# A hybrid decoder step on one core: initial states and last adds on VectorE, plain products in two halves of 64 columns

## The chip, the cores and the metric

The kernel runs on one core of a Trainium2 chip. The metric is the time of one launch in device microseconds. One core has TensorE (PE; its weight loads are listed as PEld), VectorE (DVE), ScalarE (ACT), GpSimd (POOL) and SyncE (SP, which here issues nearly all the DMAs). All arithmetic is in fp32 or in its form for TensorE, fp32r.

## The reference

One layer of a decoder for a prompt of 256 tokens and 8 samples of 4 tokens, 288 tokens in all. The input is normed and multiplied by w_in into queries, keys, values and `u`. Queries, keys and values go through attention with a window of 128, `u` through a state space layer:

```python
z = rmsnorm(x, p['attn_norm_g']) @ p['w_in']
q, k, v, u = split_projection(z)
...
bu = jnp.einsum('ntgh,gph->ntgp', uf.astype(jnp.complex64), B_bar)
h0 = lax.complex(h0_re.astype(jnp.float32), h0_im.astype(jnp.float32))
bu = bu.at[:, 0].add(A_bar * h0)
_, h = lax.associative_scan(ssm_combine, (a, bu), axis=1)
y = jnp.real(jnp.einsum('ntgp,ghp->ntgh', h, C)) + D_skip * uf
...
g = jax.nn.gelu(y_ssm)
ssm_out = g * jax.nn.sigmoid(g @ p['w_glu'] + p['b_glu'])
mix = concatenate([rmsnorm(attn, ...), rmsnorm(ssm_out, ...)])
h = x + mix @ p['w_out']
y = h + jnp.square(jax.nn.relu(rmsnorm(h, ...) @ p['w_mlp_up'])) @ p['w_mlp_down']
```

There are 64 groups of 16 channels with 64 complex states each. `h0` are the states with which the samples start.

## The kernel before

Activations lie transposed: 128 features of a tile on the partitions, the 288 tokens along the free axis. The weights come in steps of two tiles of 128 input features by 512 output features (0.5 MB), in four slots of `w_raw`.

Two kinds of product use them. `gemm_full` multiplies plain fp32 weights as they arrive, one product of 128 x 128 weights by 128 x 288 tokens for each input tile `k` and each of four output tiles `o`; the trace lists such a product as two records. It makes the five groups of w_in (`g_u0`, `g_u1`, `g_kv`, `g_q0`, `g_q1`: 16 x 4 products each) and `glu0`, the first half of w_glu (8 x 4). `gemm` uses weights that ScalarE and VectorE have split into a high and a low part (`w_hi`, `w_lo`), with three products of one record each; it makes the second half of w_glu, w_out and the MLP, from 237 us to the end.

The state space layer works in two halves of 16 pairs of groups. Before it, VectorE builds the tables of the rotation angles (`tables`), adds up the squares of the input (`fold`, from `x_sq` to `ssq`) and, when TensorE has added `ssq` over the partitions (unit `rms_x`) and ScalarE has taken the root, forms 1/root in `r_b` and scales `g_u0` with it to `u_t`. Then, for each half:

- `project_pair` on TensorE: two products a pair with 32 rows of `b_w` each, a bank for the real and one for the imaginary part. TensorE makes two pairs and then one input tile of `g_u1` (of `g_q0` in the second half), which the trace shows as 8 records. Pair n needs the banks of pair n - 2.
- `turn_in` on VectorE: for each pair two products of 576 elements from PSUM and `tables`, to `states` and to `turn_0` or `turn_1`. Two pairs share a turn buffer.
- `add_turned` on GpSimd: for each two pairs (m = 0 to 7) two adds of 576 elements, `states` and `turn`. From m = 2 on, `turn_in` waits for the adds that free its turn buffer (`turn_added`).
- `scan_samples` and `scan` on VectorE, behind all eight adds: `h0` is added to the samples' first states, then come scans of chunks of 32 tokens with carries between them. `project_out` of a finished group stands between two scans.
- `turn_out` on VectorE, `copy_last` on GpSimd, `project_states` on TensorE (strips of 32 columns), `y_out` on VectorE.

`h0` is turned ahead of all this on GpSimd: two products of 448 elements, two sums of 224 and a product of 512, behind the tables.

Every engine follows its own list, in the order written; semaphores join them. Between attention and w_out, TensorE's list is `mix` over input tiles, with small units between them. One is `sum_over_features(UNIT["rms_a"], ...)`, which needs its bank free, so it waits until VectorE has read the unit `wo0s` (L745, `s_relu<-psum,r_s`). Helpers record most operations under one line: L1360 is `mm`, L745 is VectorE's `tt`, L1285 GpSimd's `tt`, L870 the reciprocal, L906 the scan.

Of the kernel before, what the change touches and what calls it, by code (L numbers as in the profile page):

```python
# [8 lines left out]
ALU = mybir.AluOpType  # L9
# [12 lines left out]
P = 128  # L22
# [3 lines left out]
QT = ATTN_WIDTH // P  # L26
# [70 lines left out]
def _small_columns():  # L97
    at = 0
    for name, width in (("g_in", KT), ("g_mlp", KT), ("g_attn", QT), ("g_ssm", QT), ("d_skip", QT),
# [9 lines left out]
CONST = {"ones": slice(0, 128), "ident": slice(128, 256), "head_mean": slice(256, 384),  # L109
         "delta": slice(384, 768)}  # L110
N_CONST = 768
SAMPLE_KEYS = WINDOW + SAMPLE
SLOPES = [2.0 ** (-8.0 * (h + 1) / N_HEADS) for h in range(N_HEADS)]


def build_program(nc, ins, outs):
    ctx = ExitStack()
    with ctx:
# [139 lines left out]
        def banks(unit, n=OUTS, cols=TOK):  # L258
            b = 4 * (unit % 2)
            return psum[:, b:b + n, 0:cols]  # L260
# [460 lines left out]
        def _(dve):  # L721
# [22 lines left out]
            def tt(out, x, y, op):  # L744
                return nc.vector.tensor_tensor(out, x, y, op)  # L745
# [140 lines left out]
            def turn_in(half, n):  # L886

                u, j = UNIT[f"bu{half}"], HALF_PAIRS * half + n
                m, jj = n // 2, n % 2
                b = 4 * (u % 2) + 2 * jj  # L890
                arrived = psum[:, b:b + 2, 0:TOK].rearrange("p r (c s) -> p r c s", s=CHUNK)
                if jj == 0 and m >= 2:
                    dve.wait_ge(turn_added, 8 * half + m - 1)
                part_full(dve, u, n)
                re, im = (tab4[:, k, j, :].unsqueeze(1).unsqueeze(1).to_broadcast([P, 2, NCHUNK, CHUNK])
                          for k in (T_RE, T_IM))
                tt(st5[:, :, :, n, :].rearrange("p c r s -> p r c s"), arrived, re, ALU.mult)
                crossed = turn4[m % 2][:, :, ::-1, CHUNK * jj:CHUNK * jj + CHUNK]
                tt(crossed.rearrange("p c r s -> p r c s"), arrived, im, ALU.mult).then_inc(evacuated[u % 2], 1)

            def scan_chunk(half, c):

# [63 lines left out]
                nc.vector.scalar_tensor_tensor(q3[:, 4 * m:4 * m + 4, :], q3[:, 4 * m:4 * m + 4, :],  # L966
                                               stat[:, 80:81], buf, ALU.mult, ALU.mult).then_inc(q_ready, 1)

            for n in range(HALF_PAIRS):
                turn_in(0, n)  # L970
            dve.wait_ge(decay_filled, DEC_SEQ)
            dve.wait_ge(decay_zeroed, 2)
            dve.wait_ge(h0_turned, 1)
            dve.wait_ge(turn_added, 8)
            scan_samples(0)
            scan(0, range(4))
            project_out("g_u1", u3[:, 4:8, :])
# [7 lines left out]
            dve.wait_ge(last_copied, 4)  # L985
            for n in range(HALF_PAIRS):
                turn_in(1, n)
            dve.wait_ge(turn_added, 16)
            scan_samples(1)
            scan(1, range(2))  # L990
            project_out("g_q0", q3[:, 0:4, :])
# [280 lines left out]

        @block.gpsimd
        def _(pool):
            own = [0]

            def link(ins_):
                own[0] += 1
                ins_.then_inc(pool_done, 1)

            def linked():
                pool.wait_ge(pool_done, own[0])

            def tt(out, x, y, op):
                return nc.gpsimd.tensor_tensor(out, x, y, op)  # L1285


            nc.gpsimd.memset(mov_b[:, 8192:8704].bitcast(F32), 0.0).then_inc(warm_filled, 1)
            nc.gpsimd.memset(dec3[:, :, 0:1], 0.0).then_inc(decay_zeroed, 1)
            nc.gpsimd.memset(decs4[:, :, :, 0], 0.0).then_inc(decay_zeroed, 1)  # L1290

            pool.wait_ge(h0_loaded, 16)
            pool.wait_ge(cos_sin_ready, 1)
            parts = [h0_prod[:, k * 448:(k + 1) * 448].rearrange("p (r j n) -> p r j n", r=2, n=7) for k in range(2)]
            later = h0v[:, :, :, 1:DEC_BATCH]
            for k in range(2):
                angle = tab4[:, T_COS + k, :, DEC_SEQ - 1:CHUNK - 1:DEC_SEQ].unsqueeze(1) \
                    .to_broadcast([P, 2, PAIRS, DEC_BATCH - 1])
                link(tt(parts[k], later, angle, ALU.mult))
            linked()  # L1300
            link(tt(later[:, 0, :, :], parts[0][:, 0, :, :], parts[1][:, 1, :, :], ALU.add))
            link(tt(later[:, 1, :, :], parts[0][:, 1, :, :], parts[1][:, 0, :, :], ALU.subtract))
            linked()
            rho = disc3[:, MAG, :].unsqueeze(1).unsqueeze(3).to_broadcast([P, 2, PAIRS, DEC_BATCH])
            tt(h0v, h0v, rho, ALU.mult).then_inc(h0_turned, 1)

            def add_turned(half):

                for m in range(HALF_PAIRS // 2):
                    part_read(pool, UNIT[f"bu{half}"], 2 * m + 1)  # L1310
                    cols = slice(2 * CHUNK * m, 2 * CHUNK * m + 2 * CHUNK)
                    re, im = st4[:, :, 0, cols], st4[:, :, 1, cols]
                    tt(re, re, turn4[m % 2][:, :, 0, :], ALU.subtract)
                    tt(im, im, turn4[m % 2][:, :, 1, :], ALU.add).then_inc(turn_added, 1)

            def copy_last(half):

                for o in range(4):
                    k = 4 * half + o
                    js = slice(4 * o, 4 * o + 4)  # L1320
                    pool.wait_ge(turned_out, k + 1)
                    tt(last4[half][:, :, js, 0], st5[:, LAST_CHUNK, :, js, CHUNK - 1],
                       ot6[:, k % 2, :, LAST_CHUNK, :, CHUNK - 1], ALU.add)
                    tt(last4[half][:, :, js, 1:9], st5[:, NCHUNK - 1, :, js, DEC_SEQ - 1:CHUNK:DEC_SEQ],
                       ot6[:, k % 2, :, NCHUNK - 1, :, DEC_SEQ - 1:CHUNK:DEC_SEQ], ALU.add) \
                        .then_inc(last_copied, 1)

            for half in range(2):
                add_turned(half)
                copy_last(half)  # L1330
            pool.wait_ge(last_copied, 8)
            unit_full(pool, UNIT["y1"])
            nc.gpsimd.memset(q_blk[:, :], 0.0).then_inc(q_blk_zero, 1)

            def add_group(g, unit, buf, past=0):

                unit_read(pool, unit, past)
                tt(h3[:, 4 * g:4 * g + 4, :], h3[:, 4 * g:4 * g + 4, :], tb4[:, buf, :, :], ALU.add) \
                    .then_inc(added, 1)

            def relu_lo(g, past=0, split_before=0):
                pool.wait_ge(hid_hi, past * 4 + (split_before + g + 1))
                tt(b4[:, 4 * g:4 * g + 4, 1, :], sr4[:, g % 2, :, :], b4[:, 4 * g:4 * g + 4, 0, :].bitcast(F32),
                   ALU.subtract).then_inc(hid_lo, 1)

            for g in range(4):
                relu_lo(g)
            with pool.Fori(0, N_BLOCKS - 1) as b:
                for g in range(4):
                    add_group(g, N_UNITS + g, g % 2, b)  # L1350
                for g in range(4):
                    relu_lo(g, b, split_before=4)
            for g in range(3):
                add_group(g, N_UNITS + g, g % 2, N_BLOCKS - 1)
# [3 lines left out]
        def _(pe):  # L1358
            def mm(out, lhs_t, rhs, start=True, stop=True):
                return nc.tensor.matmul(out, lhs_t, rhs, start=start, stop=stop)  # L1360
# [23 lines left out]
            def gemm_full(name, first_step, n_steps, mov, ready=None, part=None):  # L1384

                unit = UNIT[name]
                part = part or range(STEP_K * n_steps)
                if part.start == 0:
                    unit_free(pe, unit)
                for k in part:  # L1390
                    n, kk = first_step + k // STEP_K, k % STEP_K
                    if k == 0 and n == 0:
                        pe.wait_ge(w_first, 16)
                    elif kk == 0 or k == 1 and n == 0:
                        pe.wait_ge(raw_loaded[n % SLOTS], (n // SLOTS + 1) * 16)
                    if ready:
                        ready(k)
                    for o in range(OUTS):
                        last_mm = mm(banks(unit)[:, o, :], raw4[:, n % SLOTS, kk, o * P:(o + 1) * P], mov[:, k, :],
                                     start=k == 0, stop=k == n_steps * STEP_K - 1)  # L1400
                    if kk == STEP_K - 1:
                        last_mm.then_inc(step_used, 1)

# [192 lines left out]
            def mix(name, g, tiles):  # L1596

                first = QT * "sa".index(name)
                gemm(UNIT[f"wo{g}{name}"], S_WO + GROUP_STEPS * g + first // STEP_K, HALF_STEPS, b4_of[name],
                     ready=tiles_ready(mix_lo, before=first) if g == 0 else None, part=tiles)  # L1600
# [22 lines left out]
            mix("s", 0, range(5, 6))  # L1623
            attend(1)
            mix("s", 0, range(6, QT))
            mix("a", 0, range(5))
            sum_over_features(UNIT["rms_a"], ssq, squares_added, 2)
            mix("a", 0, range(5, QT))
            for g in range(1, 4):
                mix("s", g, range(QT))  # L1630
                mix("a", g, range(QT))
# [200 lines left out]
```

## Time and profile before

| | us |
|---|---|
| median of 3 runs | 1187.63 |
| lowest and highest | 1187.04, 1189.89 |
| the profiled execution | 1188.19 |
| its span | 1186.4 |
| TensorE busy | 1174.4 (99%) |
| VectorE busy | 746.8 (63%) |
| ScalarE busy | 425.9 (36%) |
| GpSimd busy | 151.3 (13%) |

The times in the rows are microseconds from the start of the span, those marked "mean ns" excepted. A timeline row is: start, length, engine, line, operation, out<-in, shape, count; in brackets stands the idle time of the engine ahead of it, and who ended it. The length of a row that merges several instructions goes to the end of the last, and a product's end overlaps the next product's start by some 0.1 to 0.2 us.

### The profile page before, as it was taken

Reading aid. Unit: us, or ns where it says so; the run is one execution under the profiler, and the core shown is the slowest. Engines: PE = TensorE matmul, PEld = TensorE weight load, DVE = VectorE, ACT = ScalarE, POOL = GpSimd, SP = SyncE. Lnnn points to the kernel's source line nnn. Section 1 sums busy time; section 2 is a strip of 40 time slices with the busy share of each in tenths; the row PEclk is TensorE's granted clock in tenths of the full one; section 3 lists DMA queues with packets and bytes.
Section 4 is the critical chain, followed back from the end, with each engine's and each line's share of the span. In section 5 each row is a group of like instructions: output and inputs, shape, how many; then the busy total and the mean of one; then the engine's idle time right before and its main releaser. Section 6 shows DMA issues by size and latency. Waiting matters only on the chain.

```text
span 1186.4 us, 20247 instructions
## 1 busy us (share of the span) xinstructions
PE 1174.4 (99%) x8492; PEld 1104.2 (93%) x8492; DVE 746.8 (63%) x745; ACT 425.9 (36%) x515; POOL 151.3 (13%) x92
## 2 busy tenths in 40 slices
PE   9999999999999999999999999999999999999998
PEld 7677576799999999999999999999999999999998
DVE  7888889899777555555455555445565455565454
ACT  6100012885454333333333333333333333333331
POOL 2432422000000000100000110000110000110000
PEclk9999999999999999999999999999999999999999
DMA  7443333434545555455455455555445554445553
GB/s 289 151 134 116 111 120 114 161 127 140 177 143 169 186 168 170 160 162 176 160 168 170 160 163 174 162 170 166 160 142 195 163 173 162 160 145 184 173 173 118
DMA packets 55192, 190.29 MB, mean 160 GB/s; under 512 B 7864, under 2 KB 10168, under 8 KB 54712
## 3 DMA queue, kind: packets, MB, share of 16 engines
q1 hardware_dynamic: 54824, 188.79, 47.9%
q8 instruction: 67, 1.10, 0.4%
q10 hardware_dynamic: 288, 0.30, 0.1%
q14 instruction: 13, 0.11, 0.0%
HBM read 185.82 MB, written 5.28 MB: 161 GB/s over the span
## 4 chain that ended last, share of the span: by engine, by line
PE 92%; DVE 5%; issue 1%; ACT 1%; DMA 0%; SPq 0%; DVEq 0%; ACTq 0%
PE psum L1360 92%; DVE states L745 1%; DVE states L906 1%; DVE out_turn L948 1%; DVE out_turn L745 1%; DVE turn L745 0%; PE psum L1479 0%; DMA w_raw<-in_w 0%; DVE w_lo L736 0%; DVE q_t L745 0%; ACT mov_b L633 0%; DVE sq_a L745 0%; ACT gate L606 0%; DVE carry_p L745 0%; DVE q_t L966 0%
## 5 line engine op out<-in xcount | busy, mean ns | idle before, releaser
L736 DVE TENSOR_TENSOR w_lo<-w_raw,w_hi 128x1024 fp32r<-128x1024 f32 x292 | 407.1, 1406 | 386.6 <-ACT w_hi L450 385.8
L1360 PE MATMUL psum<-mov_b,w_hi 128*128 128x288 f32 x2624 | 522.3, 295 | 0.3 <-ACT gate L606 0.3
L450 ACT ACTIVATE w_hi<-w_raw 128x1024 fp32r<-128x1024 f32 x292 | 306.2, 1057 | 483.8 <-PE psum L1360 483.2
L1360 PEld LDWEIGHTS psum<-mov_b,w_hi 128*128 128x128 f32 x2624 | 419.8, 188 | 1.6 <-issue 0.7
L1360 PE MATMUL psum<-mov_a,w_hi 128*128 128x288 f32 x2048 | 406.6, 295 | 0.0
L1360 PE MATMUL psum<-mov_b,w_lo 128*128 128x288 f32 x1312 | 385.3, 294 | 0.0
L1360 PEld LDWEIGHTS psum<-mov_a,w_hi 128*128 128x128 f32 x2048 | 327.7, 188 | 0.1
L1360 PE MATMUL psum<-mov_a,w_lo 128*128 128x288 f32 x1024 | 300.7, 294 | 0.0
L1360 PEld LDWEIGHTS psum<-mov_b,w_lo 128*128 128x128 f32 x1312 | 247.6, 189 | 0.0
L1360 PEld LDWEIGHTS psum<-mov_a,w_lo 128*128 128x128 f32 x1024 | 193.3, 189 | 0.0
L1360 PE MATMUL psum<-x_g,w_raw 128*128 128x288 f32 x640 | 164.2, 414 | 0.2 <-DMA w_raw<-in_w 0.2
L1360 PEld LDWEIGHTS psum<-x_g,w_raw 128*128 128x128 f32 x640 | 121.3, 192 | 41.2 <-issue 8.1
L1285 POOL TENSOR_TENSOR mov_b<-s_relu,mov_b 128x1152 fp32r<-128x1152 f32 x16 | 42.9, 2682 | 538.2 <-ACT mov_b L698 538.2
L1285 POOL TENSOR_TENSOR h_t<-h_t,t_b 128x1152 f32<-128x1152 f32 x15 | 40.1, 2673 | 330.3 <-DVE t_b L745 330.3
L1285 POOL TENSOR_TENSOR states<-states,turn 128x576 f32<-128x576 f32 x32 | 44.3, 1409 | 33.4 <-DVE turn L745 32.9
L698 ACT ACTIVATE mov_b<-s_relu 128x1152 fp32r<-128x1152 f32 x16 | 18.7, 1168 | 63.2 <-DVE s_relu L745 63.2
L906 DVE TENSOR_TENSOR_SCAN states<-decay,states 128x512 f32<-128x512 f32 x32 | 37.4, 1210 | 0.5
L745 DVE TENSOR_TENSOR states<-psum,tables 128x576 f32<-128x576 f32 x32 | 24.1, 752 | 10.1 <-PE psum L1360 9.9
L1285 POOL TENSOR_TENSOR last<-states,out_turn 128x8 f32<-128x8 f32 (+1 forms) x16 | 15.7, 1003 | 92.2 <-DVE states L745 92.2
L745 DVE TENSOR_TENSOR t_b<-psum,r_b 128x1152 f32<-128x1152 f32 (+1 forms) x19 | 22.1, 1162 | 7.5 <-PE psum L1360 7.5
L745 DVE TENSOR_TENSOR turn<-psum,tables 128x576 f32<-128x576 f32 x32 | 23.9, 746 | 0.0
L745 DVE TENSOR_TENSOR s_relu<-s_relu 128x1152 f32<-128x1152 f32 x16 | 21.7, 1358 | 0.5
(181 smaller groups left out, 520.5 us busy)
## 6 DMA issues: line engine op xcount, KB each, us to landing
w_raw<-in_w SPq DMA_DIRECT2D x335, 512.0 KB, 3.3
h_t<-in_x SPq DMA_DIRECT2D x3, 576.0 KB, 8.4
out_y<-h_t SPq DMA_DIRECT2D x3, 576.0 KB
b_w<-in_b SPq DMA_DIRECT2D x1, 1024.0 KB, 6.9
c_w<-in_c SPq DMA_DIRECT2D x1, 1024.0 KB, 7.5
k_cache<-in_kc SPq DMA_DIRECT2D x1, 1024.0 KB, 5.6
v_cache<-in_vc SPq DMA_DIRECT2D x1, 1024.0 KB, 6.3
out_kc<-in_kc SPq DMA_DIRECT2D x1, 992.0 KB
```

Of the source, the lines that this page charges most:

```text
L450: nc.scalar.activation(hi3[:, n % SLOTS, :], raw3[:, n % SLOTS, :], ACT.Copy) \
L698: nc.scalar.activation(b4[:, 4 * g:4 * g + 4, 0, :], sr4[:, g % 2, :, :], ACT.Copy) \
L736: nc.vector.tensor_tensor(lo3[:, n % SLOTS, :], raw3[:, n % SLOTS, :], hi3[:, n % SLOTS, :].bitcast(F32), ALU.subtract) \
L745: return nc.vector.tensor_tensor(out, x, y, op)
L906: link(nc.vector.tensor_tensor_scan(st4[:, c, r, :], rate[:, cols], st4[:, c, r, :], 0.0, ALU.mult, ALU.add))
L948: link(nc.vector.scalar_tensor_tensor(ot5[:, k % 2, 0, :, :], st4[:, :, 1, cols], -1.0, sin, ALU.mult, ALU.mult))
L1285: return nc.gpsimd.tensor_tensor(out, x, y, op)
L1360: return nc.tensor.matmul(out, lhs_t, rhs, start=start, stop=stop)
```

## The change

The turn of `h0`, the same five operations, moves from GpSimd's list to VectorE's, behind `turn_in` of the first two pairs. The adds of m = 7 of each half move to VectorE too, behind the last `turn_in`. `gemm_full` makes each product of 128 columns as two of 64 columns, to the lower and the upper 64 partitions of the same bank. The sum of `rms_a` stands behind six input tiles of `mix("a", 0, ...)`, not five.

```diff
+PART = P // 2
...
-                    dve.wait_ge(turn_added, 8 * half + m - 1)
+                    dve.wait_ge(turn_added, 7 * half + m - 1)
...
+            def add_last(half):
+                part_read(dve, UNIT[f"bu{half}"], HALF_PAIRS - 1)
+                cols = slice(HALF_COLS - 2 * CHUNK, HALF_COLS)
+                re, im = st4[:, :, 0, cols], st4[:, :, 1, cols]
+                link(tt(re, re, turn4[1][:, :, 0, :], ALU.subtract))
+                link(tt(im, im, turn4[1][:, :, 1, :], ALU.add))
+
+            def turn_h0():
+                dve.wait_ge(h0_loaded, 16)
+                parts = [h0_prod[:, k * 448:(k + 1) * 448].rearrange("p (r j n) -> p r j n", r=2, n=7)
+                         for k in range(2)]
+                later = h0v[:, :, :, 1:DEC_BATCH]
+                for k in range(2):
+                    angle = tab4[:, T_COS + k, :, DEC_SEQ - 1:CHUNK - 1:DEC_SEQ].unsqueeze(1) \
+                        .to_broadcast([P, 2, PAIRS, DEC_BATCH - 1])
+                    link(tt(parts[k], later, angle, ALU.mult))
+                linked()
+                link(tt(later[:, 0, :, :], parts[0][:, 0, :, :], parts[1][:, 1, :, :], ALU.add))
+                link(tt(later[:, 1, :, :], parts[0][:, 1, :, :], parts[1][:, 0, :, :], ALU.subtract))
+                linked()
+                rho = disc3[:, MAG, :].unsqueeze(1).unsqueeze(3).to_broadcast([P, 2, PAIRS, DEC_BATCH])
+                tt(h0v, h0v, rho, ALU.mult).then_inc(h0_turned, 1)
...
-            for n in range(HALF_PAIRS):
+            for n in range(2):
                 turn_in(0, n)
+            turn_h0()
+            for n in range(2, HALF_PAIRS):
+                turn_in(0, n)
+            add_last(0)
             dve.wait_ge(decay_filled, DEC_SEQ)
             dve.wait_ge(decay_zeroed, 2)
             dve.wait_ge(h0_turned, 1)
-            dve.wait_ge(turn_added, 8)
+            dve.wait_ge(turn_added, 7)
+            linked()
             scan_samples(0)
...
             for n in range(HALF_PAIRS):
                 turn_in(1, n)
-            dve.wait_ge(turn_added, 16)
+            add_last(1)
+            dve.wait_ge(turn_added, 14)
+            linked()
             scan_samples(1)
...
-            pool.wait_ge(h0_loaded, 16)
-            pool.wait_ge(cos_sin_ready, 1)
...
-            tt(h0v, h0v, rho, ALU.mult).then_inc(h0_turned, 1)
...
-                for m in range(HALF_PAIRS // 2):
+                for m in range(HALF_PAIRS // 2 - 1):
                     part_read(pool, UNIT[f"bu{half}"], 2 * m + 1)
...
-                        last_mm = mm(banks(unit)[:, o, :], raw4[:, n % SLOTS, kk, o * P:(o + 1) * P], mov[:, k, :],
-                                     start=k == 0, stop=k == n_steps * STEP_K - 1)
+                        for at in range(0, P, PART):
+                            last_mm = mm(banks(unit)[at:at + PART, o, :],
+                                         raw4[:, n % SLOTS, kk, o * P + at:o * P + at + PART], mov[:, k, :],
+                                         start=k == 0, stop=k == n_steps * STEP_K - 1)
...
-            mix("a", 0, range(5))
+            mix("a", 0, range(6))
             sum_over_features(UNIT["rms_a"], ssq, squares_added, 2)
-            mix("a", 0, range(5, QT))
+            mix("a", 0, range(6, QT))
```

## Rows read from the trace of the kernel before

**Rows 1.** The page, chain that ended last: share of the span by engine.

```profile
PE 92%; DVE 5%; issue 1%; ACT 1%; DMA 0%; SPq 0%; DVEq 0%; ACTq 0%
```

**Rows 2.** TensorE's waits: for whom, us in total, times, longest.

```profile
PE psum L1360 <- DVE states L745: 2.4, 4, 1.3
PE psum L1360 <- issue: 2.0, 1, 2.0
...
PE psum L1360 <- DVE s_relu L745: 0.9, 1, 0.9
```

**Rows 3.** Timeline of TensorE, from the end of `g_u0` on.

```profile
35.60 2.10 PE L1360 MATMUL psum<-x_g,w_raw 128*128 128x288 f32 x8
39.67 1.25 PE L1360 MATMUL psum<-u_t,b_w 32*128 32x288 f32 x8 [1.96 <-issue]
40.84 3.90 PE L1360 MATMUL psum<-x_g,w_raw 128*128 128x288 f32 x8
...
49.43 2.21 PE L1360 MATMUL psum<-x_g,w_raw 128*128 128x288 f32 x8
...
192.48 0.69 PE L1360 MATMUL psum<-states,c_w 128*32 128x288 f32 x8 [1.33 <-DVE states L745]
```

**Rows 4.** Stretches: length, TensorE busy (count), granted clock, DMA share, GB/s.

```profile
41.40:42.00 0.60, 0.60 (x3) 0.50 0.02 7
...
190.00:192.00 2.00, 1.15 (x5) 1.00 0.75 256
```

**Rows 5.** Timeline of VectorE, folds of the squares and start of `u_t`.

```profile
18.70 1.52 DVE L745 TENSOR_TENSOR ssq<-x_sq 128x288 f32<-128x288 f32 x1
...
26.38 1.25 DVE L745 TENSOR_TENSOR x_sq<-x_sq 128x576 f32<-128x576 f32 x2
...
28.05 0.17 DVE L831 TENSOR_SCALAR disc<-disc 128x32 f32<-128x32 f32 x1
...
39.11 1.55 DVE L745 TENSOR_TENSOR u_t<-psum,r_b 128x288 f32<-128x288 f32 x4
```

**Rows 6.** Timeline of VectorE, `turn_in` of the third and fourth pair.

```profile
45.94 0.76 DVE L745 TENSOR_TENSOR states<-psum,tables 128x576 f32<-128x576 f32 x1 [2.28 <-PE psum L1360]
...
47.94 0.74 DVE L745 TENSOR_TENSOR turn<-psum,tables 128x576 f32<-128x576 f32 x1
```

**Rows 7.** Groups of VectorE by shape up to 215 us: busy, mean ns, idle before.

```profile
L745 DVE TENSOR_TENSOR prod<-tables 128x512 f32<-128x512 f32 x2 | 1.3, 689 | 0.0
...
L745 DVE TENSOR_TENSOR states<-states,small 128x256 f32<-128x256 f32 x2 | 1.3, 634 | 5.8 <-POOL states L1285 5.8
```

**Rows 8.** Timeline of GpSimd: turn of h0, first adds, first copy of last states.

```profile
18.02 3.44 POOL L1285 TENSOR_TENSOR h_prod<-small,tables 128x448 f32<-128x448 f32 x2 [16.20 <-DVE tables L745]
...
43.74 2.76 POOL L1285 TENSOR_TENSOR states<-states,turn 128x576 f32<-128x576 f32 x2 [19.06 <-DVE turn L745]
...
105.09 1.27 POOL L1285 TENSOR_TENSOR last<-states,out_turn 128x8 f32<-128x8 f32 x1 [34.08 <-DVE states L745]
```

**Rows 9.** Timeline of TensorE: whole products, strips of 32 columns, halves of 64.

```profile
65.33 41.01 PE L1360 MATMUL psum<-x_g,w_raw 128*128 128x288 f32 x168
...
107.27 0.67 PE L1360 MATMUL psum<-states,c_w 128*32 128x288 f32 x8
107.75 0.67 PE L1360 MATMUL psum<-out_turn,c_w 128*32 128x288 f32 x8
108.35 4.15 PE L1360 MATMUL psum<-x_g,w_raw 128*128 128x288 f32 x16
...
254.71 2.84 PE L1360 MATMUL psum<-pt_head,v_tok 128*64 128x128 f32 x48
...
259.18 1.47 PE L1479 MATMUL psum<-const,s_head 128*128 128x128 f32 x12
```

**Rows 10.** Timeline of VectorE: start of the first scan, `q_t` between the second half's scans.

```profile
71.15 0.63 DVE L745 TENSOR_TENSOR states<-states,small 128x256 f32<-128x256 f32 x1 [2.97 <-POOL states L1285]
...
166.19 1.36 DVE L745 TENSOR_TENSOR q_t<-psum,r_b 128x1152 f32<-128x1152 f32 x1 [0.49 <-PE psum L1360]
```

**Rows 11.** Timeline of VectorE ahead of the sum of `rms_a`.

```profile
287.24 1.35 DVE L745 TENSOR_TENSOR s_relu<-psum,r_s 128x1152 f32<-128x1152 f32 x1
```

More of the change, by code:

```diff
@@ L1274, in _ @@
         def _(pool):
[L1275 to L1282, printed above, removed]
             def tt(out, x, y, op):
@@ L1290, in _ @@
             nc.gpsimd.memset(decs4[:, :, :, 0], 0.0).then_inc(decay_zeroed, 1)
-            pool.wait_ge(h0_loaded, 16)
-            pool.wait_ge(cos_sin_ready, 1)
[L1294 to L1304, printed above, removed]
-            tt(h0v, h0v, rho, ALU.mult).then_inc(h0_turned, 1)
             def add_turned(half):
-                for m in range(HALF_PAIRS // 2):
+                for m in range(HALF_PAIRS // 2 - 1):
                     part_read(pool, UNIT[f"bu{half}"], 2 * m + 1)
```

## The prediction

> **What bounds the kernel now.** I read the chain that ended last first: TensorE is 92% of it [rows 1]. So a microsecond is gained or lost only where TensorE stands still, runs at a lower clock, or takes longer over the same products. Then TensorE's waits: together they are a few microseconds of 1186.4; those that this change can touch are 1.96 us put down to issue, 2.4 us for VectorE's states and 0.9 us for `s_relu` [rows 2]. Then the timeline around each of them.
>
> The wait of 1.96 us is where the first projection has ended (35.60 + 2.10 = 37.70) and the pair products must wait until VectorE has scaled `u_t`; they start at 39.67 [rows 3]. The four products of `g_u1` behind them take 3.90 us where the same four take 2.21 later [rows 3]: TensorE's clock is 0.50, the 1.2 GHz level, in that stretch, after the idle time of 1.96 us; after the idle time of 1.33 us at 192.48 the stretch around it stays at 1.00 [rows 3, 4]. So that one wait costs 1.96 + 1.69 = 3.65 us.
>
> **Step 1: the state turn leaves GpSimd.** From 18.02 on GpSimd's turn of h0 runs beside VectorE's sums of `x_sq`. The sum of 288 elements at 18.70 takes 1.52 us; undisturbed it is part of a whole fold of 1.67 us (26.38 to 28.05), so some 0.46 + 0.04. From 18.70 to 26.38 are 7.68 us, where 0.46 and two folds of 1.77 with their gaps make 4.1: VectorE loses 3.6 us to GpSimd [rows 5]. Without it `u_t` could start at 35.5 instead of 39.11 [rows 5], but its product ends at 37.70, so it starts at 37.73 and TensorE at 37.73 + 0.56 (39.11 to 39.67) = 38.29: 1.38 us earlier, with 0.6 us of idle time left. I expect no fall of the clock behind 0.6 us.
>
> **Step 2: the state turn arrives on VectorE**, behind the first two pairs. Before, the second pair's `turn_in` ends at 43.66, 3.99 us after TensorE's start (45.94 less 2.28 of idle time) [rows 3, 6]; now at 38.29 + 3.99 = 42.28. The hole of 2.28 us that was there shrinks to about 0.6, since the slow stretch goes. The turn is two products of 448 elements, two sums of 224, one product of 512. An operation on 512 elements takes 0.69 us, one on 256 with every fourth element read 0.63 [rows 7]. One operand of the two products is read that way. Below: 2 x 0.6 + 2 x 0.35 + 0.65 = 2.6 us; above, with the products at the rate of 0.63 per 256, 2 x 1.1 + 2 x 0.4 + 0.65 = 3.7. I take 2.8, nearer to the 512 row, as the other operand and the result lie in runs of 7.
>
> Now the collision. The same second pair sets off GpSimd's first two adds of 576 elements, 2.76 us [rows 8], and both engines have two operands in SBUF. At 18.70 VectorE stood behind GpSimd; at 105.09 GpSimd's add of 8 elements takes 1.27 us, because VectorE's large products run [rows 5, 8]. The two take turns by the instruction, so I put the whole 2.76 on VectorE's turn: 5.56 us. Bounds: 2.6 (GpSimd stays behind) and 3.7 + 2.8 = 6.5.
>
> What is queued behind it: `turn_in` of pairs 2 and 3, and behind those TensorE's pairs 4 and 5, which need their banks. In numbers: 42.28 + 5.56 = 47.84; two `turn_in` as from 45.94 to 48.68, 2.74 us, to 50.58; pair 5 and the start of the third piece of `g_u1` 0.75 us later (48.68 to 49.43) [rows 3, 6], at 51.33 instead of 49.43. **Late by 1.90 us**, with the 1.38 and the 1.69 already in it. TensorE runs out of work at about 45.6 (38.29, 1.17 of pairs, 2.2, 2.0, 2.2) and waits to 49.2. That is 3.6 us, longer than the idle time behind which the clock fell before, so I expect the fall here: **1.7 us more** (0 to 2.5: pair 5 may run slow too). What follows in this half is TensorE's own pace, and its next 41 us have no idle time [rows 9], so nothing takes the loss back.
>
> **Step 3: the last add moves to VectorE.** It takes away a wait of 2.97 us for GpSimd and adds two operations of 576 elements, about 1.35 us: VectorE's scan starts 1.6 us earlier [rows 10]. In the first half that buys nothing: TensorE has no wait there. In the second VectorE waits for TensorE anyway before `q_t` (0.49 us, now about 2.0) and everything up to TensorE's wait of 1.33 us hangs on that [rows 3, 10]. **Zero**, from 0 to -0.4. If the cover of 0.49 us were gone the most it could buy is TensorE's 1.33.
>
> **Step 4: the sum of `rms_a` one tile later.** TensorE waits 0.9 us there for `s_relu`, which ends its read at 288.59 [rows 2, 11]. Twelve products more ahead of it are 1.6 us, and use a step already split. **-0.9.** The root then comes 0.7 us later; VectorE asks for it only after h_t and two `w_lo`, 1.36 + 2.36 us behind `s_relu`, so that is hidden.
>
> **Step 5: products in two halves.** 352 plain products (320 of w_in, 32 of w_glu) become 704. A product is two records; 160 records more take 41.01 - 2.21 = 38.80 us, 0.485 us a product [rows 3, 9]. Do two halves of 64 columns run beside each other? The `pt_head` products are just that: 48 records in 2.84 us, where 12 of full width and the same 128 moving columns take 1.47 us [rows 9]; one after another they would be some 5.9. And four strips of 32 columns with 288 moving columns make four products in 0.48 us [rows 9]. So no bulk gain and no bulk loss. From the two I take 2 ns less a product (bounds -5, the 0.48 of the strips, and +12, a tenth of the 0.12 us that the change of shape costs at the last strip, per product). Of the 352, 64 lie between 166.19 and 212, where VectorE sets the end; the other 288 give **-0.6** (-1.4 to +3.5). The array changes its shape twice more around the sum of `rms_x` and around one turn of probabilities: a piece of eight records is 2.21 us where eight in a long stretch are 1.94, so up to 0.3 us each round: **+0.6**.
>
> The Trainium skill (TensorE: Matmul & The Clock Gate, Measured speedup vs the span model) has three column tiles of 32 at 2.38 times one, not 3 times. By that two halves would give about 1.6 instead of 2, an estimate from that page, some 0.13 us more for each of 288 products and a time near 1228; the strips in the trace show nothing of it.
>
> **Sum.** Against the profiled execution's 1188.19 us (span 1186.4): +1.90 + 1.7 + 0 - 0.9 - 0.6 + 0.6 = +2.7, 1190.9. That execution is 0.56 above the median of the runs, so 1190.3.
>
> **The rivals.**
> (a) The collision happens, but the clock stays up: 1.7 less, 1188.6. For it: the fall came once only. Against: 3.6 us is the longest idle time of the kernel. Chance 0.12.
> (b) GpSimd's adds stay behind VectorE's chain. Then the turn is 2.8 us, the third piece starts at 42.28 + 2.8 + 2.74 + 0.75 = 48.57, 0.86 early, and no clock falls: -0.86 - 0.9 + 0, 1185.9. Against it stand 18.70 and 105.09, where the one that waited got in between. Chance 0.19.
> (c) Halves are dearer than wholes. It decides from 5 ns a product on; at the bound of 12 ns it is +3.5 instead of -0.6, 1194.4, clearly slower. For it: weights are loaded twice as often, and each change of shape is seen to cost. Chance 0.14.
> (d) The halves overlap only in part: 20 us or more. The rows of `pt_head` are against it. Chance 0.03.
> (e) Faster: (b) together with halves at the lower bound and no price for shapes, -0.86 - 0.9 - 1.4 and the 0.4 of step 3, 1184.1 or less. Chance 0.08.
> The forecast keeps 0.44, itself from 1188.8 to 1192.6 by the bounds of steps 2 and 5.
>
> **How the numbers follow.** A change of this kernel can be told from none from about 0.3%, 3.6 us: below 1184.1 or above 1191.2. Slower: (c), (d) and a third of the forecast, 0.32. Faster: (e) and the edge of (b), 0.10. The range goes from (b) nearly to (c), 1185.2 to 1194.0, and leaves out (d), (e) and the far end of (c).
>
> **What would show it.** `x_sq` folds of 1.7 us each and `u_t` at 37.7; GpSimd's first two adds and VectorE's turn of h0 stretched by one another from 42.3 on; an idle TensorE of over 3 us about 46 to 49 and 0.50 in the clock behind it; DVE waiting about 2 us before `q_t`; no wait at the sum of `rms_a`; 0.48 to 0.49 us a product in the long stretch of `g_u1`. I am wrong if VectorE's turn takes 3 us (rival b), or if that stretch has another pace (c, d).

## The result and the profile after

| | before | after |
|---|---|---|
| median of 8 runs, us | 1187.95 | 1191.88 |
| lowest and highest | 1187.04, 1191.53 | 1190.90, 1192.65 |
| the profiled execution | 1188.19 | 1192.62 |
| its span | 1186.4 | 1190.8 |

The ratio after to before is 1.003, with an interval of 1.002 to 1.0039. So the change makes the kernel slower, by 3.9 us in the medians. The interval leaves out 1 and takes in 1.003: the loss is clear, but on which side of the forecast's bound of 0.3% it lies is not. The time lies in the stated range and 1.6 us above the stated time.

TensorE's waits in the changed kernel answer to [rows 2] (for whom, us in total, times, longest):

```profile
PE psum L1370 <- DVE turn L746: 3.7, 1, 3.7
PE psum L1370 <- DVE states L746: 2.0, 4, 0.8
...
PE psum L1370 <- ACT x_g L461: 0.7, 1, 0.7
PE psum L1370 <- issue: 0.7, 1, 0.7
```

The wait put down to issue has shrunk from 2.0 to 0.7 us and the one for `s_relu` is gone, but one wait of 3.7 us for VectorE's `turn` is new. Where it stands, the timeline of TensorE says, which answers to [rows 3]:

```profile
30.00 7.98 PE L1370 MATMUL psum<-x_g,w_raw 128*64 128x288 f32 x64
38.66 1.25 PE L1370 MATMUL psum<-u_t,b_w 32*128 32x288 f32 x8 [0.68 <-issue]
...
43.87 2.16 PE L1370 MATMUL psum<-x_g,w_raw 128*64 128x288 f32 x16
49.71 0.81 PE L1370 MATMUL psum<-u_t,b_w 32*128 32x288 f32 x1 [3.68 <-DVE turn L746]
...
52.21 4.00 PE L1370 MATMUL psum<-x_g,w_raw 128*64 128x288 f32 x16
...
69.74 40.96 PE L1370 MATMUL psum<-x_g,w_raw 128*64 128x288 f32 x336
110.63 0.69 PE L1370 MATMUL psum<-states,c_w 128*32 128x288 f32 x8
...
196.25 0.69 PE L1370 MATMUL psum<-states,c_w 128*32 128x288 f32 x8 [0.76 <-DVE states L746]
```

The third piece of `g_u1` starts at 52.21 instead of 49.43 and takes 4.00 us where the second took 2.16. The long stretch starts at 69.74 instead of 65.33, 4.4 us late, and its 84 products take 40.89 us to the next row; before they took 40.94 (65.33 to 106.27). The cause is in the timeline of VectorE (start, busy time, engine and operation, the last number the count, idle time ahead in brackets):

```profile
24.14 0.46 DVE L746 TENSOR_TENSOR ssq<-ssq,x_sq 128x288 f32<-128x288 f32 x1
...
38.10 1.55 DVE L746 TENSOR_TENSOR u_t<-psum,r_b 128x288 f32<-128x288 f32 x4 [2.53 <-PE psum L1370]
...
42.56 3.11 DVE L746 TENSOR_TENSOR h_prod<-small,tables 128x448 f32<-128x448 f32 x2
45.71 1.79 DVE L746 TENSOR_TENSOR small<-h_prod 128x224 f32<-128x224 f32 x2
47.54 0.70 DVE L746 TENSOR_TENSOR small<-small,disc 128x512 f32<-128x512 f32 x1
48.15 0.76 DVE L746 TENSOR_TENSOR states<-psum,tables 128x576 f32<-128x576 f32 x1
```

GpSimd's two adds in its own timeline:

```profile
42.73 4.21 POOL L1310 TENSOR_TENSOR states<-states,turn 128x576 f32<-128x576 f32 x2 [40.91 <-DVE turn L746]
```

The last fold ends at 24.60 instead of 28.13 [rows 5]. The turn of h0 takes from 42.56 to 48.15, 5.59 us, and GpSimd's two adds beside it take 4.21 us instead of 2.76 [rows 8]. The granted clock of three stretches (where they lie, length, TensorE busy, clock, DMA share, GB/s):

```profile
48.00:49.00 1.00, 0.00 (x0) 1.00 0.68 274
50.00:51.00 1.00, 1.00 (x6) 0.50 0.00 0
...
272.00:273.00 1.00, 1.00 (x6) 0.50 0.15 57
```

The clock falls to the 1.2 GHz level with the wait of 3.68 us and is there until about 56 us, as forecast. It falls a second time from about 271 to 275 us, between attention and w_out. There twelve products of transposes take 2.10 us instead of 1.47. The forecast has no such fall, and the profiled execution of before has none there.

### The profile page after: what moved, and what is told of

Its sections match the earlier page's. It is cut to its first block, busy times and chain, and to the rows that moved or that the text cites. A ratio compares the mean times of both kernels' runs of the same rounds, so it can differ in the third digit from the quotient of the medians.

```text
span 1190.8 us, 21655 instructions
## 1 busy us (share of the span) xinstructions
PE 1177.0 (99%) x9196; PEld 1074.5 (90%) x9196; DVE 751.8 (63%) x754; ACT 425.8 (36%) x515; POOL 140.6 (12%) x83
## 4 chain that ended last, share of the span: by engine, by line
PE 92%; DVE 6%; issue 1%; DMA 1%; ACT 0%; SPq 0%
PE psum L1370 91%; DVE states L746 2%; DVE states L933 1%; DVE turn L746 1%; DVE out_turn L975 1%; DVE out_turn L746 1%; DMA h_t<-in_x 1%; PE psum L1492 1%; DVE h_prod L746 0%; DVE q_t L746 0%; DVE small L746 0%; ACT gate L607 0%; DVE carry_p L746 0%; DVE q_t L993 0%; ACT au L555 0%
## 5 line engine op out<-in xcount | busy, mean ns | idle before, releaser
L1370 PE MATMUL psum<-x_g,w_raw 128*64 128x288 f32 x1280 | 162.8, 411 | 0.8 <-ACT x_g L461 0.7
L1370 PEld LDWEIGHTS psum<-x_g,w_raw 128*64 128x64 f32 x1280 | 92.5, 138 | 68.3 <-issue 12.1
L1310 POOL TENSOR_TENSOR states<-states,turn 128x576 f32<-128x576 f32 x28 | 40.3, 1462 | 57.9 <-DVE turn L746 57.8
L1370 PE MATMUL psum<-u_t,b_w 32*128 32x288 f32 x72 | 20.1, 463 | 5.9 <-DVE turn L746 3.7
L1370 PEld LDWEIGHTS psum<-u_t,b_w 32*128 32x128 f32 x72 | 8.8, 190 | 17.1 <-DVE turn L746 8.2
```

## The experiments

All runs of the kernel before in the two sets of experiments (29 and 31) fall into groups by the mean granted clock of a run: 1.000 goes with 1187.1 to 1187.6 us, 0.999 with 1188.0 to 1188.7, 0.997 mostly with 1189.4 to 1190, and 0.996 with 1191.1 to 1191.7. So the same kernel sometimes has no fall of the clock, sometimes one or more. The mean clock of a run does not say where the fall was; only the profiled executions do. The two sets ran on different chips, each with its own runs of the kernel before. The first has e_pool_waits, e_h0_only, e_halves_only and e_late_whole. The table keeps apart the runs with a clock of 1.000, in which parts below 1 us can be compared:

| kernel | runs | median | runs at 1.000 | their median |
|---|---|---|---|---|
| before, first set | 29 | 1187.48 | 16 | 1187.21 |
| before, second set | 31 | 1188.06 | 14 | 1187.30 |
| after | 8 | 1191.88 | 0 | |
| e_h0_only | 6 | 1193.74 | 0 | |
| e_pool_waits | 11 | 1188.34 | 0 | |
| e_halves_only | 12 | 1187.98 | 4 | 1187.06 |
| e_last_only | 10 | 1187.83 | 4 | 1186.84 |
| e_sum_only | 10 | 1187.12 | 2 | 1186.30 |
| e_h0_back | 10 (one of 1644 us, not in its ratio) | 1187.99 | 2 | 1185.47 |
| e_late_whole | 12 | 1184.92 | 9 | 1184.80 |
| e_late | 9 | 1184.62 | 9 | 1184.62 |

**e_h0_only: the move of the turn alone**, in the kernel before; GpSimd's list loses the turn, as in the change.

```diff
-            for n in range(HALF_PAIRS):
+            for n in range(2):
+                turn_in(0, n)
+            turn_h0()
+            for n in range(2, HALF_PAIRS):
                 turn_in(0, n)
```

> The kernel before, with the turn of h0 alone moved to VectorE behind the second pair (GpSimd keeps all eight adds, whole products, sum of rms_a as before). If this move is the whole loss: u_t 1.4 us earlier, then an idle time of 3.6 us and the slow clock, 4 to 5 us slower than before, about 1192.5. If the halves of 64 columns or the last adds carry the loss: at most 1189.

Measured: 1193.74, ratio 1.0045 (1.003 to 1.0061). TensorE's waits show the same long wait for `turn`, and `s_relu` is back:

```profile
PE psum L1356 <- DVE turn L745: 3.9, 2, 3.6
...
PE psum L1356 <- DVE s_relu L745: 0.8, 1, 0.8
```

This one edit makes the whole loss and more, 6.3 us against the median of before where 4 to 5 were expected; the other parts give some of it back. No run of it has a clock above 0.997. The profiled execution is one of the two fastest (1191.91, clock 0.997); where the other four, at 0.996 and 1193.7 to 1194.5, lose 2 us more, no trace shows.

**e_pool_waits: the collision taken away**, in the changed kernel.

```diff
+            pool.wait_ge(h0_turned, 1)
             for half in range(2):
                 add_turned(half)
```

> The changed kernel, with one wait more on GpSimd: its first adds stand behind the turn of h0, so they can't run beside it. The theory of the collision: VectorE's turn takes 2.8 to 3.2 us instead of 5.6, TensorE waits about 1 us instead of 3.7 before the third two pairs, its clock stays at 1.00 there, and the whole is some 5.5 us faster than the changed kernel, about 1186.5. The rival, that the turn itself is this slow on VectorE because of its strided operands: 5.6 us as before, 1191.9.

Measured: 1188.34, ratio 1.0001 (0.9991 to 1.0012); 3.5 us faster than the changed kernel, not 5.5. The timeline of VectorE:

```profile
43.03 1.88 DVE L746 TENSOR_TENSOR h_prod<-small,tables 128x448 f32<-128x448 f32 x2
44.95 0.70 DVE L746 TENSOR_TENSOR small<-h_prod 128x224 f32<-128x224 f32 x2
45.68 0.69 DVE L746 TENSOR_TENSOR small<-small,disc 128x512 f32<-128x512 f32 x1
46.29 0.75 DVE L746 TENSOR_TENSOR states<-psum,tables 128x576 f32<-128x576 f32 x1
```

And of GpSimd, whose adds now start behind it:

```profile
46.45 5.49 POOL L1310 TENSOR_TENSOR states<-states,turn 128x576 f32<-128x576 f32 x4 [44.63 <-DVE small L746]
```

The same five operations take 43.03 to 46.29, 3.26 us, when GpSimd adds nothing beside them: 2.33 us of the 5.59 were the collision. The rival, that the turn is this slow by itself, falls; but it had a share, since 3.26 is more than the 2.8 of the forecast. TensorE still waits 1.8 us for `turn`, and the clock still falls there and once more at about 268 us in this execution:

```profile
PE psum L1371 <- DVE turn L746: 1.8, 2, 1.4
```

The stretch behind it (columns as above):

```profile
50.00:52.00 2.00, 2.00 (x10) 0.50 0.04 8
```

And the third piece of `g_u1`, which lies in it:

```profile
50.04 3.53 PE L1371 MATMUL psum<-x_g,w_raw 128*64 128x288 f32 x16
```

The wait is 0.8 us longer than expected and the piece takes 3.53 us instead of 2.16. These two are about the 1.8 us by which the median missed the expectation.

**e_late_whole and e_late: the turn where VectorE has room.** e_late is the changed kernel with this edit; e_late_whole has whole products of 128 columns besides.

```diff
-            for n in range(2):
-                turn_in(0, n)
-            turn_h0()
-            for n in range(2, HALF_PAIRS):
+            for n in range(HALF_PAIRS):
                 turn_in(0, n)
             add_last(0)
+            turn_h0()
```

> The changed kernel with the turn of h0 behind the last adds of the first half (GpSimd is idle then, and TensorE has the rest of g_u1 and g_kv to do) and with whole products of 128 columns. Theory: the turn costs 2.8 us of VectorE that the earlier scan (1.6) and the room before the first output of states (1.2) cover; TensorE keeps the 1.4 us of the earlier u_t, loses no clock at 40 us (1.7) and has no wait at the sum of rms_a (0.9): about 1184. If that room is not there, TensorE waits some 1 us for the states and it is 1185.

> The changed kernel with the turn of h0 behind the last adds of the first half, products in two halves kept; it differs from e_late_whole in the halves alone. Halves alone gave 0.1 to 0.2 us in the runs without a fall of the clock, so: the same as e_late_whole within 0.5 us, most runs at 1184.6. Rival, that halves cost or save by the changes of shape, now that the pair products wait less: more than 1 us apart.

Measured: 1184.92, ratio 0.9974 (0.9966 to 0.9983), and 1184.62, ratio 0.9969 (0.9959 to 0.9979). Both are faster than both kernels, e_late by 7.3 us against the changed one. In e_late_whole VectorE's turn stands here, and its output is there just in time:

```profile
67.34 1.89 DVE L746 TENSOR_TENSOR h_prod<-small,tables 128x448 f32<-128x448 f32 x2
...
102.17 2.56 DVE L746 TENSOR_TENSOR states<-states,tables 128x2304 f32<-128x2304 f32 x1
```

TensorE takes it up here:

```profile
104.87 0.69 PE L1368 MATMUL psum<-states,c_w 128*32 128x288 f32 x8
```

The output ends at 104.73 and TensorE begins with it at 104.87, with no idle time shown ahead; the long stretch before it, from 63.84 and 40.94 us long, would have let it begin at 104.78. So the 3.5 us of VectorE's time for the turn (67.34 to 70.88) cost TensorE 0.1 us at most. e_late in TensorE's timeline:

```profile
38.29 1.25 PE L1368 MATMUL psum<-u_t,b_w 32*128 32x288 f32 x8 [0.68 <-issue]
...
43.50 2.16 PE L1368 MATMUL psum<-x_g,w_raw 128*64 128x288 f32 x16
...
46.31 2.16 PE L1368 MATMUL psum<-x_g,w_raw 128*64 128x288 f32 x16
...
62.85 40.96 PE L1368 MATMUL psum<-x_g,w_raw 128*64 128x288 f32 x336
```

The third piece starts at 46.31, against 52.21 in the changed kernel, and the long stretch at 62.85, against 69.74. All nine runs have a clock of 1.000. Halves and whole products are 0.2 us apart in the medians at 1.000, or 0.3 when each is set against the runs of before of its own set.

**e_halves_only: halves alone**, in the kernel before.

```diff
-                        last_mm = mm(banks(unit)[:, o, :], raw4[:, n % SLOTS, kk, o * P:(o + 1) * P], mov[:, k, :],
-                                     start=k == 0, stop=k == n_steps * STEP_K - 1)
+                        for at in range(0, P, PART):
+                            last_mm = mm(banks(unit)[at:at + PART, o, :],
+                                         raw4[:, n % SLOTS, kk, o * P + at:o * P + at + PART], mov[:, k, :],
+                                         start=k == 0, stop=k == n_steps * STEP_K - 1)
```

> The kernel before, with the plain products in two halves of 64 columns as the only change. Theory: the halves run beside each other, 0.487 us for both, and the extra changes of shape cost some tenths: 1187.5 to 1189. Rival, halves dearer by 5 to 12 ns a product: 1189.5 to 1192. If the halves are what makes the clock fall near 270 us in the changed kernel, the fall is here too and costs 1.5.

Measured: ratio 1.0002 (0.9993 to 1.0012), and 1187.06 against 1187.21 at a clock of 1.000. The rival (halves dearer) falls, as does any gain that could be seen. Four of its runs, the profiled one among them, have a clock of 1.000, so halves don't make it fall each time. Whether they make a fall more frequent (8 of 12 runs are below 1.000, 13 of 29 of before) these runs can't tell.

**e_sum_only: the sum of `rms_a` alone**, `mix("a", 0, range(6))` ahead of it instead of `range(5)`, in the kernel before.

> The kernel before with the sum of rms_a one input tile later as its only change. Theory: the wait of 0.9 us goes and nothing comes for it, 1186.3 where the clock doesn't fall, against 1187.2. Rival, the later root holds up VectorE and the splits behind it: no gain.

Measured: 1186.30 in its two runs at 1.000 against 1187.30, so 1.0 us; over all runs the ratio is 0.9997 (0.9988 to 1.0006), too wide to tell. In the profiled execution the wait for `s_relu` is gone.

**e_last_only: the last adds alone**, `add_last(0)` and `add_last(1)` on VectorE and one pair of adds fewer on GpSimd, in the kernel before.

> The kernel before with the last adds of each half alone moved to VectorE. Theory: VectorE's scans start 1.5 us earlier and the gain is spent waiting for TensorE, 0 us, 1187.2 where the clock doesn't fall. Rival: the end moves with the scans, 0.5 to 1.3 us faster.

Measured: 1186.84 in its four runs at 1.000 against 1187.30, 0.5 us; over all runs the ratio is 1.0003 (0.9992 to 1.0014). The profiled execution has a wait of 1.3 us before the states as before, and one of 1.7 instead of 2.0 before the first pairs, which this edit can't reach. So the 0.5 us is seen in few runs only and its place was not found. The profiled execution shows something else: it has no fall at 41 us, where that of before has one.

```profile
39.44 1.25 PE L1373 MATMUL psum<-u_t,b_w 32*128 32x288 f32 x8 [1.73 <-issue]
40.61 2.21 PE L1373 MATMUL psum<-x_g,w_raw 128*128 128x288 f32 x8
...
64.14 41.01 PE L1373 MATMUL psum<-x_g,w_raw 128*128 128x288 f32 x168
```

From the first pairs to the long stretch it takes 24.70 us, before 25.66 (39.67 to 65.33). So a fall whose one slow piece takes 1.69 us more costs 0.96 us by the long stretch, and the groups of before at 0.999 and 1.000 are 0.9 us apart: the rounds of pairs and pieces behind it take the rest back (from the third piece to the fourth 2.91 us behind the fall, 3.64 without one).

**e_h0_back: everything but the move of the turn**; the changed kernel with the turn at its old place on GpSimd.

```diff
             for n in range(2):
                 turn_in(0, n)
-            turn_h0()
```

GpSimd's list has the five operations again, ahead of its adds.

> The changed kernel with the turn of h0 back on GpSimd at its old place; halves, last adds on VectorE and the later sum stay. If the place of the turn is the only loss of the change: 0.9 us faster than before for the sum, 0 for the last adds, 0.2 for the halves, 1186.1 where the clock doesn't fall. If another part carries a loss too: 1187.5 or more.

Measured: 1185.47 in its two runs at 1.000, 1.8 us below before; the ratio over all is 0.9991 (0.998 to 1.0003). That is 0.6 us below the 1186.1 expected. 1.0, 0.5 and 0.2 us of the three single edits make 1.7, so no other part carries a loss that could be seen. Six of the ten runs lie at 0.997. The profiled execution (0.999, 1187.08) has its fall elsewhere than before: the clock is 1.00 from 40 to 48 us and 0.50 from 266 to 268, and the run is 1.6 us above those at 1.000.

## Why the prediction was right or wrong

The direction and the mechanism of the loss were forecast, and the size was 1.2 us too small (+2.7 against +3.9). The median came down beyond the 0.3% line, the side that had been given 0.32, by less than the interval can tell. That the size came so near is in part luck: two terms of step 2 cancel, and two terms of the clock missed in opposite directions. By the steps:

- **Step 1** held. The folds run at 1.7 us each and VectorE is ready at 35.6 (33.62 + 1.94 of the reciprocal). `u_t` starts at 38.10 and not 37.73, mostly since TensorE ends `g_u0` 0.3 us later: it waited 0.7 us for `x_g` at the start (before: 0.2 us for a DMA). TensorE's idle time is 0.68 us, and the clock stays up.
- **Step 2, the turn**: 5.59 us against 5.56, but two of its terms missed and cancelled. The turn by itself takes 3.26 us, not 2.8: two products of 448 elements take 1.88 us, 0.94 each, nearer to the strided row of [rows 7] than to the other. Their result lies without gaps, not in runs of 7 as the forecast has it. The collision takes 2.33 us, not 2.76, as GpSimd pays its part: its adds are 1.45 us longer. The Trainium skill (SBUF — State Buffer, SBUF: two separate sides) has VectorE and GpSimd hold a shared pair of ports exclusively for a whole instruction, VectorE when it has two SBUF inputs and GpSimd's instruction reads SBUF. The trace agrees: both lengthened each other here, and `turn_in`, which reads PSUM and one table, takes 0.75 us beside GpSimd's adds (from 50.97 on) as without them.
- **Step 2, the clock** is where the sum was mis-sized, in four places. Behind the wait the pair products ran slow too: 49.71 to 52.21 is 2.50 us where the forecast had 49.2 to 51.33, so the third piece started 0.88 us late, 0.37 of it from the later start. The slow piece itself took 1.84 us more, against 1.7. "Nothing takes the loss back" was wrong: from the third piece to the long stretch are 17.53 us, in e_late, without the fall, 16.54, so by the long stretch the slow piece cost 0.99 us and not 1.84. For the same reason the fall at 41 us in the kernel before, priced at 1.69, costs 0.96, and half of that kernel's runs are without a fall. The forecast took this wait's whole 1.96 + 1.69 = 3.65 us as its price. And there can be a second fall at 271 us, 1.5 us in the profiled execution (TensorE's rows are 3.92 us behind those of before at 266.56 and 5.46 at 276.35), to which the forecast gave nothing. Rival (a), the clock staying up, is refuted: the clock is 0.50 behind the wait in the profiled execution, and no run of the changed kernel has a clock above 0.998 or a time below 1190.9.
- **Step 3** was close to zero as said. VectorE waits 1.81 us before `q_t`, 2.0 forecast. The single edit gives 0.5 us in few runs.
- **Step 4** held: 0.9 forecast, 1.0 measured alone, in two runs.
- **Step 5** held: a product is 0.487 us in either form (40.89 us for 84 against 40.94). The changes of shape cost 0.2 us at the sum of `rms_x` (29.32 to 30.00 instead of 29.30 to 29.78) and 0.15 at the turn of probabilities, and the shorter pieces of eight products (4.03 us instead of 4.08) give back about as much. Rivals (c) and (d) are refuted.
- **Rival (b)**, that GpSimd stays behind, is refuted by both timelines. Rival (e) with it.

Added up from e_late, which differs in the place of the turn alone: 1184.6 us, and 6.9 us by which the long stretch starts later (69.74 against 62.85), make 1191.5. The median is 1191.88, and the runs lie from 1190.9 at a clock of 0.998 to 1192.65 at 0.996; that the slower ones are those with the second fall was seen in the profiled one alone.

What stays open is what decides, from run to run of the same kernel, whether the clock falls at about 41 us and between 264 and 275 us. What the runs show: in the three kernels whose profiled execution has an idle time of 1.4 us or more ahead of pairs 4 and 5 (the changed one, e_h0_only and e_pool_waits) the clock fell there in each of these executions, and none of their 25 runs is at 1.000. All nine runs of e_late, where that idle time is gone, are at 1.000; of e_late_whole nine of twelve.

## What to carry to other kernels

Work that moves to an engine costs its place, not only its length. The same five operations cost 4 to 6 us against their old place on GpSimd when they stood behind the second pair, where TensorE waits for VectorE and GpSimd adds at once. 25 us later they cost TensorE 0.1 us at most, and the kernel is 0.9 us faster than with them on GpSimd (1184.62 against 1185.47, at a clock of 1.000). Before a move, look for who else starts on the same event and reads SBUF, and for the stretch in which the waiting engine has other work. And a fall of the clock in one profiled execution should be checked against the clocks of all runs before it is put into a sum, and its price read where the next long stretch starts, not from the slow piece alone.

## What the runs showed of the hardware that was not expected

- The granted clock of a kernel on one core varies between executions: 30 of 60 runs of the kernel before have 1.000, the others 0.996 to 0.999, with times up to 4.6 us apart within a set. An idle TensorE of 1.7 to 2.0 us ahead of the first pairs was followed by a fall in two profiled executions (before, e_sum_only) and by none in three (e_halves_only, e_last_only, e_h0_back).
- The clock also fell with no idle time ahead: in the changed kernel, e_pool_waits and e_h0_back it fell between 264 and 271 us, right behind `pt_samp` products with 16 moving columns, while TensorE was never idle. In the other profiled executions the same products were followed by no fall.
- Two products of 448 elements take 1.88 us, 0.94 each, where one of 512 elements without a step takes 0.69. One operand is read at every fourth element and the other in runs of 7; which of the two makes it slower was not tried apart.
- One run of e_h0_back had a mean clock of 0.655 and took 1644 us, with the same kernel as its other runs. It has no trace.
